# Rotary turning on VectorE, rotated score parts in pairs, and differential heads normed along the row

## What was changed

- The rotary turn (MLA queries and key, queries and key of the grouped attention) is no product any more: VectorE multiplies each block of 32 partitions with the sine of its partner block into a scratch row, multiplies the row with the cosine and adds. The key of MLA is kept once.
- In MLA the rotated parts of a pair of heads are multiplied together: the first head's from partitions 0 to 63, the second's from 64 to 127, block by block in turn, into the two heads' banks, ahead of the other 128 elements, which are added to them.
- A differential head's values come out by query rows. ScalarE squares them and sums along the row, VectorE scales by the root, and four transposes turn them back.
- In the LRU the last two gate columns (y) stand together behind the last recurrent column, in a group of four units.
- At the start the first gains come with the activations, the activations are loaded in other parts and another order, the parameters are loaded later, and the sums of squares are split over two units. The statistics ahead of the even layer stand one unit later.

```diff
     def kr_rope():
-        p.take("kr")
-        p.mark("perm", "perm", "kr")
-        p.give("kr")
-        p.mark("kr", "kr", 1)
-        p.mark("kr", "kr", 0)
+        p.mark("turned", "turned", "kr")
         p.step("kr_rope")
...
     def scores(hd):
-        p.take("sc", hd)
+        if hd % 2 == 0:
+            p.take("sc", hd)
+            p.take("sc", hd + 1)
         p.mark("sc", "sc", hd)
         p.give("sc", hd)
...
-            c = 0 if q < 7 else -1
-            p.after(0, lambda q=q: conv(q))
-            p.after(2 + c, lambda q=q: gates(q))
-            p.after(3 + c, lambda q=q: decay(q))
+        c = -1 if q == 6 else 0
+        p.after(0, lambda q=q: conv(q))
+        p.after(2 + c, lambda q=q: gates(q))
+        p.after(3 + c, lambda q=q: decay(q))
+        if q < 7:
             p.after(4 + c, lambda q=q: scan(q))
...
+    g = p.group(4, REGM, "X")
+    p.close()
+    y_out(6, g, 0, ("out", "g", g, 1))
+    p.after(0, lambda: (product(6), scan(7), y_out(7, g, 2, ("out", "g", g, 3))))
+    p.after(1, lambda: product(7))
...
-    p.after(0, even_stats)
-    p.after(1, even_stats2)
-    p.after(2, lambda: spread_end("final", "RF", M0))
+    p.after(1, even_stats)
+    p.after(2, even_stats2)
+    p.after(3, lambda: spread_end("final", "RF", M0))
...
             load(0, 0)
-            for j in range(1, 4):
-                load(0, j)
-                load_h(j)
+            load_h(1)
+            load(0, 1)
+            load_h(2)
+            load(0, 2)
+            load(0, 3)
+            load_h(3)
             load(1, 0)
+            load_h(4)
             load(1, 1)
-            load_h(4)
+            load_h(5)
             load(2, 0)
-            load_h(5)
+            load_h(6)
             load(2, 1)
+            s.dma_start(par[:, :], A["par"]).then_inc(s_par, 16)
...
-            def turn_rows(bank, rows, n):
-                t.matmul(bank[:, 0:n], perm, rows, start=True, stop=True).then_inc(sems["perm"], 1)
...
-                for q0, q1, k1, c0 in ((16, 144, 144, 0), (144, 272, 272, 144), (0, 16, 16, 416)):
-                    o = bank[0:q1 - q0, c0:c0 + k1]
-                    t.matmul(o, qn[:, q0:q1], kn[:, 0:k1], start=True, stop=False)
-                    m = t.matmul(o, qr[:, q0:q1], kr[j][:, 0:k1], start=False, stop=True)
+                blocks = ((16, 144, 144, 0), (0, 16, 16, 416), (144, 272, 272, 144))
+                if j == 0:
+                    pair = (own("sc", hd), own("sc", hd + 1))
+                    t.wait_ge(*when("turned", q))
+                    if q == 0:
+                        t.wait_ge(*when("turned", "kr"))
+                    for q0, q1, k1, c0 in blocks:
+                        for r0, bank in zip((0, 64), pair):
+                            t.matmul(bank[0:q1 - q0, c0:c0 + k1], qr[r0:r0 + 64, q0:q1], kr[r0:r0 + 64, 0:k1],
+                                     start=c0 == 0, stop=False)
+                    t.wait_ge(*when("qn", q))
+                    t.wait_ge(*when("k", q))
+                bank = PB[plan.bank["sc", hd][0]]
+                for q0, q1, k1, c0 in blocks:
+                    m = t.matmul(bank[0:q1 - q0, c0:c0 + k1], qn[:, q0:q1], kn[:, 0:k1], start=False, stop=c0 == 144)
...
+            def weigh_rows(hd, V, vj, b, vready):
+                bank = own("pv", hd)
...
+                for qt in range(2):
+                    o = bank[:, 128 * qt:128 * qt + 128]
+                    for kt in range(2):
+                        m = t.matmul(o, buf[b][:, 256 * kt + 128 * qt:256 * kt + 128 * qt + 128],
+                                     Vt[:, kt, 128 * vj:128 * vj + 128], start=kt == 0, stop=kt == 1)
+                m.then_inc(sems["pv"], 1)
+
+            def turn_out(q):
+                bank = own("ot", q)
+                t.wait_ge(*when("on", q))
+                for i in range(4):
+                    m = t.transpose(bank[:, 128 * i:128 * i + 128], tA[:, 128 * i:128 * i + 128], ident)
+                m.then_inc(sems["ot"], 1)
...
-                a.activation(tA, OT, ACT.Square).then_inc(sems["sqh"], 1)
+                for i in range(4):
+                    c = slice(128 * i, 128 * i + 128)
+                    m = a.activation(tA[:, c], OT[:, c], ACT.Square, accum_out=ssq[:, i:i + 1])
+                m.then_inc(sems["sqh"], 1)
...
-            def rope(rows, name, ready, n, cos, sin):
-                b = plan.bank[name][0]
-                v.wait_ge(*ready)
-                v.tensor_tensor(rows, rows, cos, mult)
-                then(v.tensor_tensor(PB[b][:, 0:n], PB[b][:, 0:n], sin, mult))
+            def turn_rows(rows, cos, sin, other):
+                for r in range(0, 128, 32):
+                    p = r ^ 32
+                    m = v.tensor_tensor(other[r:r + 32], rows[p:p + 32], sin[p:p + 32], mult)
+                then(m)
                 v.wait_ge(s_vec, vec[0])
-                v.tensor_tensor(rows, rows, PB[b][:, 0:n], add).then_inc(s_bank[b], 1)
+                then(v.tensor_tensor(rows, rows, cos, mult))
+                v.wait_ge(s_vec, vec[0])
+                v.tensor_tensor(rows, rows, other, add).then_inc(sems["turned"], 1)
...
+            def o_root(q):
+                v.wait_ge(*when("sqh", ("o", q)))
+                v.tensor_scalar(ssq, ssq, 1.0 / 128, 1e-5, mult, add).then_inc(sems["ms"], 1)
+                v.wait_ge(*when("root", ("o", q)))
+                v.reciprocal(ssq, ssq).then_inc(sems["rt"], 1)
...
+                for i in range(4):
+                    c = slice(128 * i, 128 * i + 128)
+                    m = v.tensor_scalar(tA[:, c], OT[:, c], ssq[:, i:i + 1], None, mult)
+                m.then_inc(sems["on"], 1)
+
             def o_norm(q, silu):
-                b = plan.bank["hsp", q][0]
-                v.wait_ge(*when("hsp", q))
+                b = plan.bank["ot", q][0]
+                v.wait_ge(*when("ot", q))
...
-                v.scalar_tensor_tensor(OT, OT, subg, PB[b][:, :], mult, mult).then_inc(s_bank[b], 1)
-                v.wait_ge(*when("out", "hsp", q))
                 v.wait_ge(*when(*silu))
-                v.tensor_tensor(OT, OT, buf["gp"], mult).then_inc(sems["og"], 1)
+                v.scalar_tensor_tensor(OT, PB[b][:, :], subg, buf["gp"], mult, mult).then_inc(s_bank[b], 1)
```

More of the change, by code:

```diff
@@ L20, in param_columns @@
     at = 0
-    for name, n in (("norm_mix0", 16), ("norm_mix1", 16), ("norm_ffn0", 16), ("norm_ffn1", 16), ("norm_final", 16),
+    for name, n in (("norm_mix1", 16), ("norm_ffn0", 16), ("norm_ffn1", 16), ("norm_final", 16),
                     ("ln_even", 16), ("ln_odd", 16), ("final2", 16), ("q_norm", 4), ("kv_norm", 4),
@@ L63, in weight_units @@
     seq += ffn(0)
-    seq += [("lru_x0", i, 8, 256) for i in range(2)] + [("lru_in", i, 4, 512) for i in range(28)]
-    seq += [("lru_y7", i, 8, 256) for i in range(2)]
+    seq += [("lru_x0", i, 8, 256) for i in range(2)] + [("lru_in", i, 4, 512) for i in range(24)]
+    seq += [("lru_x7", i, 8, 256) for i in range(2)] + [("lru_y", i, 4, 512) for i in range(4)]
     seq += [("lru_o", i, 4, 512) for i in range(16)]
@@ L74 @@
 NU = len(SEQ)
-H_PARTS = [(0, 1), (1, 2), (2, 4), (4, 8), (8, 12), (12, 16)]
+H_PARTS = [(0, 1), (1, 2), (2, 4), (4, 6), (6, 8), (8, 12), (12, 16)]
 FIRST_PIECES = {0: (0, 0), 1: (0, 1), 2: (0, 2), 3: (0, 3), 4: (1, 0), 6: (1, 1), 9: (2, 0), 11: (2, 1)}
@@ L249, in make_plan @@
     p.after(0, lambda: p.step("h_squares"))
-    p.after(1, lambda: p.step("h_sums"))
+    p.after(1, lambda: p.step("h_sums", 1, 3))
+    p.after(2, lambda: p.step("h_sums", 3, 6))
     p.after(3, stats0)
@@ L498, in product, with y_out @@
         p.step("product", q, h_free)
-    for q in range(9):
-        tiles = (REG[0:2] if q < 8 else []) + (WIDE[2:4] if 0 < q < 8 else REGM[0:2] if q else [])
-        g = p.group(4 if 0 < q < 8 else 2, tiles, "X", 0, "norm_mix1" if q == 0 else None)
-        p.close()
[L504 to L508, removed]
-            c = 0 if q < 7 else -1
-            p.after(0, lambda q=q: conv(q))
-            p.after(2 + c, lambda q=q: gates(q))
-            p.after(3 + c, lambda q=q: decay(q))
-            p.after(4 + c, lambda q=q: scan(q))
[L514 to L521, removed]
-            p.after(1, lambda q=q: product(q - 1))
+    def y_out(q, g, at, ready):
+        p.step("yg_out", q, g, at)
+        for i in range(2):
+            p.give("g", g, at + i)
+        p.at["yg", q] = p.at[ready]
+    for q in range(8):
+        both = 0 < q < 7
+        g = p.group(4 if both else 2, REG[0:2] + (WIDE[2:4] if both else []), "X", 0, "norm_mix1" if q == 0 else None)
+        p.close()
+        p.step("xb_out", q, g)
+        for i in range(2):
+            p.give("g", g, i)
+        p.at["xb", q] = p.at["out", "g", g, 1]
+        c = -1 if q == 6 else 0
[3 more added lines that the diff above has]
+        if q < 7:
+            p.after(4 + c, lambda q=q: scan(q))
+        if both:
+            halves(g, (2, 3), "yg", [("yl", q - 2)] if q > 1 else [lru_last["y"]])
```

(144 more changed lines are left out.)

33 lines of the change are left out of this document (4 added, 29 removed).

## What the kernel has to compute

```python
def apply_rope(x, cos, sin):                       # MLA: 64 elements of a head, halves of 32
    x1, x2 = jnp.split(x, 2, axis=-1)
    return jnp.concatenate([x1 * cos - x2 * sin, x2 * cos + x1 * sin], axis=-1)

scores = (jnp.einsum('bqhd,bkhd->bhqk', qn, k_nope)      # 128 elements
          + jnp.einsum('bqhd,bkd->bhqk', qr, k_rope))    # 64 turned elements, one key for all heads
...
p = jax.nn.softmax(s1, axis=-1) - lam * jax.nn.softmax(s2, axis=-1)   # differential heads
yb = jnp.einsum('bhqs,bshd->bqhd', p, v)
yb = rms_norm_2(yb, b_subln_g, 1e-5) * (1.0 - lambda_init)            # over the head's 128 elements
y = jnp.concatenate([ya, yb], axis=-1) * jax.nn.silu(gate)
```

## Baseline

| | before |
|---|---|
| time, median of 3 | 3097.82 us (3097.08 to 3100.83) |
| profiled execution, its own time | 3098.14 us |
| its span in the trace | 3096.4 us |
| TensorE matmul busy | 3076.8 us (99%) |
| TensorE weight load busy | 2896.6 us (94%) |
| VectorE busy | 1811.9 us (59%) |
| ScalarE busy | 1445.2 us (47%) |
| GpSimd busy | 106.3 us (3%) |
| chain that ended last | TensorE 96%, issue 2%, VectorE 1%, ScalarE 1% |
| memory read | 529.18 MB, 172 GB/s over the span |

### Its profile

One profiled execution on the slowest core, in us unless ns is written; L12 is line 12 of the kernel. 1 busy time (PEld: TensorE's weight loads), 2 busy tenths in 40 slices (PEclk: granted clock), 3 DMA queues, 4 the chain that ended last, 5 costly groups with the idle time before them and its releaser, 6 DMA issues.

```text
span 3096.4 us, 50216 instructions
## 1 busy us (share of the span) xinstructions
PE 3076.8 (99%) x21952; PEld 2896.6 (94%) x21952; DVE 1811.9 (59%) x2176; ACT 1445.2 (47%) x1635; POOL 106.3 (3%) x127
## 2 busy tenths in 40 slices
PE   9999999999999999999999999999999999999998
PEld 8899999999999999999888888889999999998998
DVE  7665545444445557766555655555776665555654
ACT  5444433333333357755443443446455554545453
POOL 0001000000000011110000000002000001000000
PEclk9999999999999999999999999999999999999999
DMA  6324554555554554454555455554444445544453
GB/s 234 106 96 153 187 177 171 173 175 177 177 177 165 181 192 174 170 187 180 192 190 189 179 191 190 190 187 167 177 143 158 164 173 179 177 166 176 165 177 123
DMA packets 77898, 534.51 MB, mean 173 GB/s; under 512 B 8560, under 2 KB 11120, under 8 KB 14960
## 3 DMA queue, kind: packets, MB, share of 16 engines
q1 hardware_dynamic: 77392, 531.03, 48.2%
q10 hardware_dynamic: 288, 0.28, 0.0%
HBM read 529.18 MB, written 2.10 MB: 172 GB/s over the span
## 4 chain that ended last, share of the span: by engine, by line
PE 96%; issue 2%; DVE 1%; ACT 1%; POOL 0%; DMA 0%; SPq 0%; DVEq 0%; ACTq 0%; POOLq 0%
PE PB L1059 24%; PE PB L1068 16%; PE PB L1070 16%; PE PB L1069 16%; PE PB L1060 12%; PE PB L1063 2%; PE PB L1065 2%; PE PB L1064 2%; PE PB L1205 1%; PE PB L1213 0%; PE PB L1222 0%; PE PB L1223 0%; PE PB L1206 0%; PE PB L1132 0%; PE PB L1133 0%
## 5 line engine op out<-in xcount | busy, mean ns | idle before, releaser
L1583 DVE TENSOR_TENSOR WLt<-raw,WHt 128x2048 fp32r<-128x2048 f32 (+2 forms) x506 | 1140.3, 2260 | 819.4 <-ACT WHt L1287 819.3
L1287 ACT ACTIVATE WHt<-raw 128x2048 fp32r<-128x2048 f32 (+2 forms) x506 | 955.6, 1890 | 1218.5 <-PE PB L1060 589.6
L1059 PE MATMUL PB<-Xt,WHt 128*128 128x512 f32 x2656 | 949.9, 395 | 0.0
L1060 PE MATMUL PB<-Xt,WLt 128*128 128x256 f32 x2656 | 744.3, 280 | 0.0
L1068 PE MATMUL PB<-Xt,WHt 128*128 128x272 f32 (+1 forms) x2416 | 702.8, 291 | 3.5 <-DVE Xt L1586 2.8
L1070 PE MATMUL PB<-Xt,WLt 128*128 128x272 f32 (+1 forms) x2416 | 692.7, 287 | 0.0
L1069 PE MATMUL PB<-Xt,WHt 128*128 128x272 f32 (+1 forms) x2416 | 691.5, 286 | 0.0
L1059 PEld LDWEIGHTS PB<-Xt,WHt 128*128 128x128 f32 x2656 | 498.6, 188 | 101.3
L1068 PE MATMUL PB<-Ht,WHt 128*128 128x272 f32 (+1 forms) x1920 | 548.0, 285 | 0.6 <-DVE WLt L1583 0.6
L1070 PE MATMUL PB<-Ht,WLt 128*128 128x272 f32 (+1 forms) x1920 | 546.5, 285 | 0.0
L1069 PE MATMUL PB<-Ht,WHt 128*128 128x272 f32 (+1 forms) x1920 | 545.1, 284 | 0.0
(11 more groups left out here) (223 smaller groups left out, 2422.4 us busy)
## 6 DMA issues: line engine op xcount, KB each, us to landing
raw<-in_gu SPq DMA_DIRECT2D x176, 1024.0 KB, 4.7
raw<-in_dn SPq DMA_DIRECT2D x88, 1024.0 KB, 4.7
raw<-in_odd_in SPq DMA_DIRECT2D x64, 1024.0 KB, 4.7
raw<-in_even_in SPq DMA_DIRECT2D x52, 1024.0 KB, 4.8
raw<-in_lru_in SPq DMA_DIRECT2D x28, 1024.0 KB, 4.7
raw<-in_mla_o SPq DMA_DIRECT2D x16, 1024.0 KB, 4.7
raw<-in_lru_o SPq DMA_DIRECT2D x16, 1024.0 KB, 4.8
raw<-in_even_o SPq DMA_DIRECT2D x16, 1024.0 KB, 4.7
```

Source lines behind the costliest of these rows:

```text
L1059: t.matmul(o, wh, both, start=first, stop=False)
L1060: m = t.matmul(o[:, 0, :], wl, ah, start=False, stop=last)
L1287: a.activation(hi, r, ACT.Copy).then_inc(s_hi, 1)
L1583: v.tensor_tensor(lo, r, hi.bitcast(f32), sub).then_inc(s_lo, 1)
```

## On the chip

The kernel needs nearly the same time, 0.22% less.

The changed kernel takes 3091.18 us (median of 16 runs, 3090.42 to 3095.87) against 3098.67 us before (16 runs, 3097.07 to 3101.53): a ratio of 0.9978, 95% interval 0.9972 to 0.9984. By the medians it is 7.5 us faster, where 19 us were forecast and 3070 to 3088 us given as the range.

A forecast was written before the change was run, and what follows sets the result against it. TensorE, busy 99% of the span, was taken to set the end, as long as VectorE keeps up. The terms 8.5 + 2.4 + 1.7 + 4.5 + 2 = 19 us gave 3079 us, range 3070 to 3088.

The forecast's parts named there:

- permutation products: Rotary turn: 14 permutation matmuls (28 records) removed outright from TensorE, nine of 272 columns and five of 512, together 8.5 us.
- one-column products: 32 of the 72 one-column TensorE records of line 1180 go, estimated at 75 ns each, 2.4 us.
- spreads turned into transposes: Four 512-column spreads on TensorE (0.86 us each) become four transposes of 0.43 us, 1.7 us less.
- paired rotary scores: Rotary half of the scores, 11.6 us for 16 heads: row halves overlap in part, 4 to 5 us back.
- 2 us of waits: Earlier rows at the start save part of 2.8 us there, later statistics another microsecond; about 2 us.
- as long as VectorE, busy 59%, keeps up: Condition on the whole gain: work taken from TensorE's stream comes off the time only if VectorE keeps up.
- this danger for the MLA pairs: VectorE's four 32-partition operations and both score banks taken at once: 2.3 us waits in eight pairs would leave 3097 us.
- all ways to no gain: Outcomes for the whole kernel other than faster: chance 0.06 same, 0.03 slower.
- four products of 256 columns: Basis for the paired scores: four 64-row products in two row halves took 1.07 us, against 1.72 us one after the other.
- The later statistics: Part of the waits term: the later statistics may save another microsecond.
- the values by query rows: Values by query rows stream the same columns through TensorE: no gain.
- the recurrent reordering: Reordering of the recurrent part: should cancel.

## Review

### Why the prediction was wrong

The forecast was 3079 us, 19 us less, in five terms: 8.5 us for permutation products, 2.4 us for one-column products, 1.7 us for spreads turned into transposes, 4.5 us for paired rotary scores and 2 us of waits, on the condition that VectorE keeps up. The measured gain is 7.5 us (3098.67 to 3091.18 us), and more than half of it has a cause that was not in the sum.

**The main cause of what was measured.** More than half of the 7.5 us comes from a tile that grew by 64 bytes and moved the large products' operands behind it. The kernel before with nothing but 64 unused bytes at that place took 3094.11 us instead of 3098.35 us, and the changed kernel with its operands back at the old offset took 3095.74 us instead of 3091.18 us: 4.2 and 4.6 us. In the first feed-forward stage TensorE got 4813 matmuls done in 600 us with the 64 bytes and 4782 without them, in either program. This part was neither meant nor forecast; it is luck, and without it the forecast would have missed by more. The rotary turn on VectorE, which gives the change its name, is worth nothing that could be measured: with the turn alone put back on TensorE the kernel took 3090.80 us, 0.4 us from 3091.18 us. What the change gains at the old offset, 2.6 us (3098.35 to 3095.74 us), is the difference of the smaller terms below, and its 95% interval (ratio 0.9983 to 1.0001) just includes no change at all.

**The step that failed: "as long as VectorE, busy 59%, keeps up".** The products of the turn went as forecast: 8.5 us were said, and TensorE's records give 6.7 us for them and 2.4 us for restarts of the large products behind them. But a turn on VectorE now takes 2.7 us and not 1.25 us, because an operation of 32 partitions costs what one of 128 does. The groups of VectorE's operations in the changed kernel (count, busy time, mean ns) show it, 433 ns beside 443 and 683 beside 692:

```profile
L1705 DVE TENSOR_TENSOR Rt<-S,tab 32x272 f32<-32x272 f32 x36 | 15.6, 433 | 0.7
L1705 DVE TENSOR_TENSOR S<-S,tab 32x512 f32<-32x512 f32 x20 | 13.7, 683 | 0.4
...
L1708 DVE TENSOR_TENSOR S<-S,tab 128x272 f32<-128x272 f32 x9 | 4.0, 443 | 0.3
...
L1708 DVE TENSOR_TENSOR S<-S,tab 128x512 f32<-128x512 f32 x5 | 3.5, 692 | 0.2
```

The Trainium skill says in "DVE: scalar operands, raw-bit mode, write accounting and state across instructions" (the opening, ahead of section 1) that an instruction applies its program per element, in lockstep across all 128 partitions; the trace agrees with these means. Behind the turn in VectorE's order stand the softmax of the pair's second head in MLA, and the end of the turned queries in the grouped attention. TensorE waited for them for 3.2 and 5.9 us, 9.1 us that ate the 9.1 us. The proof is the run in which the four narrow operations were made one wide one, with the exchange of the halves left out: with 1.3 us a turn these waits vanished and the kernel took 3082.14 us, 9.0 us less. VectorE's busy share, 59%, said nothing of this, since it is an average; what counted was how many microseconds lay between the turn and TensorE's next need at these two places. The prediction had named this danger for the MLA pairs, at 2.3 us a pair, and left 9 in 100 for all ways to no gain; five pairs waited 0.4 to 0.9 us each, and the larger part fell in the grouped attention, where it had not looked.

**Paired scores: 4.5 us forecast, nothing got.** The halves do run beside each other: a pair's products took 1.25 us in turn and 2.03 us when issued head after head. But the price was taken from four products of 256 columns, which are all of one size. Those of 144, 16 and 272 columns, each with its own weights, took 1.25 us a pair where 0.9 us was expected. In the kernel before, where a block's two products follow each other, records of 144 columns start 0.12 us apart and most of 272 columns 0.23 us; in a pair, where the 16-column product stands between the two others and 64 partitions follow 128, it is 0.22 and 0.33 us. No run tried the blocks in another order. All score products of a pair took 3.40 us before (1.70 us a head) and take 3.05 us now (1.25 us in pairs, 0.95 and 0.85 us for the rest), 0.35 us less; of this the large product that restarts behind each head's scores takes back 0.1 us twice (0.33 us to the next one instead of 0.23 us), and the first pair product starts 0.1 us later behind the transposes. That leaves some 0.05 us a pair, 0.4 us in eight, and the last pair has a new wait of 1.3 us, of which 1.0 us stayed with the short turn. The Trainium skill, in "TensorE: Matmul & The Clock Gate", section "Why this matters for your kernels", has products at different groups of partitions run beside each other, and a small one alone take as long as one of 128 rows. The first agrees with the 1.25 us. So does the second, record by record: issued head after head, the first records of a pair (64 partitions) start 0.23, 0.21, 0.04 and 0.10 us apart, and the same blocks with 128 partitions behind the pair 0.23, 0.22, 0.04 and 0.11 us.

**Waits: 2 us forecast to go; at the start the time grew by 2.5 us.** The first product starts 0.4 us earlier and waits for data are shorter. But the sums of squares were split over two units, so that a unit's remainder of 2.29 us went ahead of the last sums; TensorE waited 2.1 us for them, and its granted clock then fell to the lower level of 1.2 GHz for a few microseconds (0.70 on average from 34 to 38 us). Putting the sums together took the wait away in the trace, but the time stayed at 3090.97 us: in that trace the clock fell instead behind the first grouped scores, which wait 2.0 us in both kernels, so what this is worth in the median is not shown. The later statistics ahead of the even layer gave the 1.3 us that the wait there had cost.

**The terms that held.** The one-column products gave 3.2 us (2.4 forecast), the spreads less the transposes 1.7 us (1.7 forecast), the values by query rows cost 0.2 us (nothing forecast), and the recurrent reordering 0.1 us, read with the operands at the old offset (it was to cancel). But the norm along the row has waits of its own that stood in no term: three times a large product waited 0.4 us for VectorE to scale the turned values, 1.1 us in all. So the sum of work taken off TensorE was sound but for the pairs; it was the path behind the work that was moved, and an offset in memory, that made the time.

### What to carry to other kernels

Work that is moved off a full engine is paid again if the next need of that engine stands close behind it: count the microseconds between the two in the timeline of the receiving engine, not its busy share, and count an operation on a quarter of the partitions as a whole one. Before a small change is credited with 0.1 to 0.2%, run the old kernel with the new tile sizes alone: here 64 bytes gave 0.14%. And where two waits of about 2 us stand in a program, taking one away may only move the place at which the clock falls.

### What the runs showed of the hardware

- The pace of the large fp32r products depended on where their operand tiles start. With the tiles 64 bytes further, products of 272 columns ran 0.65% faster (4813 instead of 4782 in 600 us), in both programs, and those of 256 columns in the last projection slower: 507 instead of 512 records in the 60 us from 3010 us, first the kernel before, then the same with the 64 bytes. Why is not known; other offsets were not tried.

```profile
3010.00:3070.00 60.00, 60.00 (x512) 60.00 (x511) 34.51 (x35) 25.34 (x23) 8.63 (x11) 1.00 0.44 156
```

```profile
3010.00:3070.00 60.00, 60.00 (x507) 60.00 (x506) 31.97 (x32) 23.23 (x22) 8.62 (x11) 1.00 0.40 139
```

- Ahead of the last microseconds, where it is low in every trace (0.50 from 3088 to 3091 us in the kernel before and the changed one), the granted clock never fell in the kernel before, and fell to its lower level once in the changed kernel and in each variant of it, but not always behind the same wait of TensorE: behind the first statistics (2.1 us) in the changed kernel, behind the first grouped scores (2.0 us; 0.57 from 2211 to 2215 us) where the first wait was gone, and behind the last pair's products, which had waited 1.3 us, where these were issued head after head (0.66 from 233 to 240 us). There the clock stayed full behind the first statistics (1.00 from 34 to 38 us), though they waited 2.1 us too.
- Float32 products of 64 partitions, issued one after another, held TensorE no shorter than those of 128 partitions at the same place of a sequence (0.23 and 0.21 us between records of 144 columns, against 0.23 and 0.22 us). Beside a product with weights of another size the records stood 0.1 us further apart than among their like: 0.22 instead of 0.12 us for 144 columns, 0.33 instead of 0.23 us for 272. This is read from the traces; no run varied it.
